# Routed experts of a decoder block: duplicates decided at once with bf16 one-hots and paid by token matmuls in three phases, all U gathers ahead of the V gathers

**Profile.** One profiled execution on the slowest core, in us unless ns is written; L12 is line 12 of the kernel. 1 busy time (PEld: TensorE's weight loads), 2 busy tenths in 40 slices (PEclk: granted clock), 3 DMA queues, 4 the chain that ended last, 5 costly groups with the idle time before them and its releaser, 6 DMA issues.

```text
span 723.6 us, 6461 instructions; the slowest of 8 cores (716.4 to 723.6 us)
## 1 busy us (share of the span) xinstructions
PE 511.4 (71%) x2508; PEld 220.8 (31%) x2508; DVE 376.2 (52%) x752; ACT 85.0 (12%) x267; POOL 209.6 (29%) x135
## 2 busy tenths in 40 slices
PE   3799999998767677587943036323395878999984
PEld 0122332343212222156623034122241334444321
DVE  0400299321100100219989999999995946583002
ACT  0000010643010010021010013300132011100000
POOL 0000000000000000004384547856788743244500
PEclk9999999999998999878865556555599799989998
DMA  9999999999999999999999999999999999989993
GB/s 269 326 340 344 341 340 346 337 337 346 346 342 341 349 345 342 345 340 339 326 344 340 344 336 326 346 341 340 336 322 342 339 342 322 333 284 289 340 341 144
DMA packets 27444, 238.60 MB, mean 330 GB/s; under 512 B 4667, under 2 KB 4923, under 8 KB 5471
## 3 DMA queue, kind: packets, MB, share of 16 engines
q0 software_dynamic: 18432, 122.10, 49.8%
q1 hardware_dynamic: 8982, 116.09, 47.1%
HBM read 249.78 MB, written 0.52 MB: 346 GB/s over the span
## 4 chain that ended last, share of the span: by engine, by line
DMA 41%; DVE 31%; PE 23%; issue 2%; POOL 2%; ACT 0%; DVEq 0%; SPq 0%; POOLq 0%
DMA ring<-weights 28%; DVE ring L1341 13%; DMA ring<-exp_v,expert_v 9%; PE sc L761 8%; PE z L422 5%; DMA ring<-exp_u,expert 3%; DVE prod L1054 2%; DVE uc L1055 2%; PE z L705 2%; DVE hot_a L1220 2%; DVE claims L1226 2%; PE yps L717 1%; PE z L472 1%; POOL ring L388 1%; PE sc L676 1%
## 5 line engine op out<-in xcount | busy, mean ns | idle before, releaser
L388 POOL DMA_INDIRECT ring<-exp_u,expert x64 | 120.7, 1886 | 281.5 <-DVE expert L1209 207.0
L1341 DVE SCALAR_TENSOR_TENSOR ring<-ring,x 128x2048 f32<-128x2048 f32 x64 | 143.8, 2285 | 10.9 <-DMA ring<-exp_u,expert 10.6
L761 PE MATMUL sc<-ring,spread 128*64 128x512 f32 x512 | 126.8, 639 | 20.6 <-DMA ring<-exp_v,expert_v 20.6
L392 POOL DMA_INDIRECT ring<-exp_v,expert_v x64 | 87.4, 1366 | 71.3 <-PE sc L761 47.0
L422 PE MATMUL z<-ring,xT 128*64 128x512 f32 x384 | 91.7, 615 | 14.9 <-DMA ring<-weights 14.9
L761 PEld LDWEIGHTS sc<-ring,spread 128*64 128x64 f32 x512 | 35.6, 145 | 97.9 <-issue 64.3
L676 PE MATMUL sc<-claims,hot_a 128*128 128x128 f32 x128 | 23.0, 363 | 48.6 <-DVE claims L1226 48.6
L422 PEld LDWEIGHTS z<-ring,xT 128*64 128x64 f32 x384 | 26.5, 141 | 65.9 <-issue 43.8
L705 PE MATMUL z<-table,hot_at 128*128 128x256 f32 x128 | 39.6, 451 | 8.5 <-ACT z L912 8.5
L422 PE MATMUL z<-ring,mT 128*64 128x512 f32 x128 | 34.1, 681 | 15.3 <-DMA ring<-weights 14.6
L717 PE MATMUL yps<-posts,hot_a 128*128 128x64 f32 x128 | 20.1, 331 | 24.6 <-DVE posts L1313 24.6
(11 more groups left out here) (256 smaller groups left out, 556.7 us busy)
## 6 DMA issues: line engine op xcount, KB each, us to landing
ring<-weights SPq DMA_DIRECT2D x54, 2048.0 KB, 37.0
xT<-x_t SPq DMA_DIRECT2D x1, 1152.0 KB, 14.3
ring<-exp_u,expert POOLq DMA_INDIRECT x64, 20.7
ring<-exp_v,expert_v POOLq DMA_INDIRECT x64, 19.3
out<-y SPq DMA_DIRECT2D x2, 256.0 KB, 2.7
xT<-x_t SPq DMA_DIRECT2D x1, 384.0 KB, 3.4
par<-params SPq DMA_DIRECT2D x1, 272.0 KB, 20.4
con<-consts SPq DMA_DIRECT2D x1, 172.0 KB
```

The costliest lines, as they stand in the source:

```text
L388: pool.indirect_dma_start(ring[n % RING][:, :], None, exp_u, bass.IndirectOffsetOnAxis(ap=expert[:, unit, k:k + 1], axis=0)).then_inc(gath ...
L392: pool.indirect_dma_start(ring[n % RING][:, :], None, exp_v, bass.IndirectOffsetOnAxis(ap=expert_v[:, unit, k:k + 1], axis=0), bounds_chec ...
L761: m = pe.matmul(sc[T * e:T * e + T, b, :], spread[:, unit, k, :], w[:, c:c + B], start=False, stop=last)
L1341: dve.scalar_tensor_tensor(out=row, in0=row, scalar=1.0, in1=x2[:].rearrange("p c f -> p (c f)"), op0=ALU.mult, op1=ALU.mult, accum_out=hi ...
```

**Starting point.**

- time, median of 3 runs: 723.27 us (721.35 to 724.11)
- profiled execution, its own time: 725.45 us
- its span, slowest core: 723.6 us
- spans of the 8 cores: 716.4 to 723.6 us
- TensorE matmul busy: 511.4 us (71%)
- VectorE busy: 376.2 us (52%)
- GpSimd busy: 209.6 us (29%)
- moved by DMA: 238.60 MB, mean 330 GB/s

**Computes.**

```python
def _peer_chunk(xc, w_peer_q, sub_keys_1, sub_keys_2, expert_u, expert_v):
...
    v1, i1 = lax.top_k(s1, TOPK)
    v2, i2 = lax.top_k(s2, TOPK)
...
    best, pos = lax.top_k(cand, TOPK)
    eidx = jnp.take_along_axis(cidx, pos, axis=-1).reshape(C, PEER_HEADS * TOPK)
    g = jax.nn.softmax(best, axis=-1).reshape(C, PEER_HEADS * TOPK)
    u = expert_u[eidx]
    h = jnp.einsum('cd,ced->ce', xc, u, preferred_element_type=jnp.float32)
    a = (jax.nn.gelu(h, approximate=False) * g).astype(xc.dtype)
    return jnp.einsum('ce,ced->cd', a, expert_v[eidx])
```

**Change tried.** The claims of a unit go into four sums, one for each group of four picks; a sum in which two claims met is dropped, and the largest of the 16 sums of an expert names its owner. Every pick whose owner has a larger name leaves its V row out, so that three and more picks of one expert share one row too. The one-hots are bf16, laid out with the pick innermost, and names are split into two bf16 parts; ScalarE makes the weighted claims. The decision is made once, for all units, ahead of the first V gather. The gates are then moved to the owners by matmuls for each token, three bf16 parts of the gate, in three phases (unit 0, unit 1, units 2 and 3), and ScalarE writes them straight into `spread`. In TILES all 64 U tiles stand in front of the 64 V tiles.

```diff
-HALVES = 2
-LOOKS = TOPK // 2
+CLASH = CLAIM + PICKS
+GROUPS = 4
+PER = TOPK // GROUPS
+PICKED = UNITS * TOPK
+PHASES = ((0, 1), (1, 2), (2, 4))
+SPAN = 2 * TOPK
+LOTS = 4
+LOT = T // LOTS
+ALONE = 64
 ABSENT = 1 << 20
...
-    seq = u[0] + u[1] + u[2]
-    for k in range(TOPK):
-        seq += [u[3][k], v[0][k]]
-    return seq + v[1] + v[2] + v[3]
+    all_u, all_v = sum(u, []), sum(v, [])
+    seq = all_u[:ALONE]
+    for i in range(PICKED - ALONE):
+        seq += [all_v[i], all_u[ALONE + i]]
+    return seq + all_v[PICKED - ALONE:]
...
-                if k == 0:
-                    pool.wait_ge(expert_ready if kind == "u" else expert_v_ready, unit + 1)
+                if k == 0 and kind == "u":
+                    pool.wait_ge(expert_ready, unit + 1)
+                elif tile == ("v", 0, 0):
+                    pool.wait_ge(expert_v_ready, 1)
                 pool.wait_ge(*freed(n))
...
                 for k in range(TOPK):
-                    c = NKEY * (unit // 2)
-                    m = pe.matmul(sc[:, 0, c:c + NKEY], hot_a[:, k, :], claims[:, k, :], start=unit % 2 == 0 and k == 0,
-                                  stop=unit % 2 == 1 and k == TOPK - 1)
+                    c = NKEY * (k // PER)
+                    pe.matmul(sc[:, unit % 2, c:c + NKEY], hot_a[:, :, k], claims_hi[:, k, :], start=k % PER == 0, stop=False)
+                    m = pe.matmul(sc[:, unit % 2, c:c + NKEY], hot_a[:, :, k], claims_lo[:, :, k], start=False,
+                                  stop=k % PER == PER - 1)
                 m.then_inc(claimed, 1)
...
+                pe.wait_ge(rq_t_ready, min(unit + 2, UNITS))
+                for group in range(GROUPS):
+                    n = GROUPS * unit + group
+                    if n >= 2:
                         pe.wait_ge(first_t_ready, n - 1)
-                    for q in range(4):
-                        m = pe.transpose(tr[:, group % 2, P * q:P * q + P], hot_a[:, 4 * group + q, :], ident)
+                    for q in range(PER):
+                        m = pe.matmul(tr[:, group % 2, P * q:P * q + P], hot_a[:, :, PER * group + q], ident_b[:, :],
+                                      start=True, stop=True)
                     m.then_inc(first_turned, 1)
...
+            def look_up(n):
...
-                    pe.wait_ge(keys_read, UNITS - 1)
+                pe.wait_ge(first_t_ready, n + 1)
+                for q in range(PER):
+                    for part in range(2):
+                        m = pe.matmul(z[:, n % 2, NKEY * q:NKEY * q + NKEY], hot_at[:, n // GROUPS, PER * (n % GROUPS) + q, :],
+                                      table[:, part, :], start=part == 0, stop=part == 1)
+                m.then_inc(looked, 1)
+
+            def turn_slots(dst, src, done):
+
+                for e in range(2):
+                    lo, hi = T * e, T * e + T
+                    m = pe.matmul(dst[lo:hi, :], src[lo:hi, :], con[lo:hi, K_IDENT + lo:K_IDENT + hi], start=True, stop=True)
+                m.then_inc(done, 1)
+
+            def turn_owners():
+
+                pe.wait_ge(owner_ready, 1)
+                pe.wait_ge(keys_read, UNITS)
+                turn_slots(yps[:, 0:T], owner[:, :], owner_turned)
+
+            def turn_coefs(phase):
+
+                pe.wait_ge(coef_ready, phase + 1)
+                pe.wait_ge(keys_read, UNITS)
+                turn_slots(misc[:, T * phase:T * phase + T], coef[:].rearrange("p u k -> p (u k)"), coef_turned)
+
+            def post(phase, lot):
...
+                n = LOTS * phase + lot
...
+                for i in range(LOT):
+                    for part in range(3):
+                        m = pe.matmul(z[:, n % 2, span * i:span * i + span], hot_p[lot][:, :, i],
+                                      posts[part][:, 0:span, LOT * lot + i], start=part == 0, stop=part == 2)
                 m.then_inc(posted, 1)
...
 
...
-            turn_first(0)
-            look_up(0, 0, LOOKS)
-            post(0)
+                turn_first(unit)
+            for n in range(UNITS * GROUPS):
+                look_up(n)
+            turn_owners()
+            pe.wait_ge(sums_out, UNITS)
...
+            turn_coefs(0)
+            for lot in range(LOTS):
+                post(0, lot)
+            beside = {(0, 0): lambda: turn_coefs(1), (1, 0): lambda: turn_coefs(2)}
+            for phase in (1, 2):
+                for lot in range(LOTS):
+                    beside[phase - 1, 4 + 2 * lot] = lambda phase=phase, lot=lot: post(phase, lot)
...
+                        pe.wait_ge(spread_ready, LOTS * min(unit + 1, len(PHASES)))
...
+            def name_claims(unit):
+
+                act.wait_ge(second_ready, unit + 1)
+                if unit:
+                    act.wait_ge(claimed, unit)
+                for k in range(TOPK):
+                    act.activation(claims_hi[:, k, :], hot_b[unit][:, :, k], ACT.Copy, scale=float(CLAIM + P * (TOPK * unit + k)))
+                act.activation(claims_lo[:, :, :], hot_b[unit][:, :, :], ACT.Copy, scale=con[:, K_PART:K_PART + 1])\
+                    .then_inc(claims_ready, 1)
+
+            def claims_out(unit):
+
+                act.wait_ge(claimed, unit + 1)
+                act.activation(claim_sums[unit][:, :], sc[:, unit % 2, :], ACT.Copy).then_inc(sums_out, 1)
+
...
+                name_claims(unit)
+                claims_out(unit)
+                for group in range(GROUPS):
+                    act.wait_ge(first_turned, GROUPS * unit + group + 1)
+                    act.activation(hot_at[:, unit, PER * group:PER * group + PER, :].rearrange("p k s -> p (k s)"),
+                                   tr[:, group % 2, :], ACT.Copy).then_inc(first_t_ready, 1)
+
+            def sum_up(n):
+
+                act.wait_ge(look_cut, n + 1)
+                for q in range(PER):
+                    k, c = PER * n + q, NKEY * q
+                    m = act.activation(z[:, n % 2, c:c + NKEY], z[:, n % 2, c:c + NKEY], ACT.Copy, accum_out=found[:, k:k + 1])
+                m.then_inc(look_read, 1)
+
...
+                    spread_out(phase, lot)
...
@@ -1217,120 +1300,100 @@
 
             def one_hot(dst, unit, half):
 
-                return dve.tensor_tensor(dst[:, :, :], con[:, K_COUNT:K_COUNT + NKEY].unsqueeze(1).to_broadcast([P, TOPK, NKEY]),
...
+                return dve.tensor_tensor(dst[:, :, :], count_rows[:, :, :],
+                                         half_id[:, unit, half, :].unsqueeze(1).to_broadcast([P, NKEY, TOPK]), ALU.is_equal)
 
             def claim(unit):
...
+                    dve.wait_ge(first_turned, GROUPS * unit)
+                else:
+                    dve.wait_ge(counts_ready, 1)
                 one_hot(hot_a, unit, 0).then_inc(first_ready, 1)
-                weighed_claims(unit, names(unit), claims_ready)
...
+                one_hot(hot_b[unit], unit, 1).then_inc(second_ready, 1)
+
+            def merge(unit):
+
+                dve.wait_ge(sums_out, unit + 1)
+                bank = claim_sums[unit][:, :]
+                dst = bank if unit else best_sums[:, :]
+                link(dve.scalar_tensor_tensor(out=dst, in0=bank, scalar=CLASH - 0.5, in1=bank, op0=ALU.is_lt, op1=ALU.mult))
+                if unit:
+                    link(dve.tensor_tensor(best_sums[:, :], best_sums[:, :], bank, ALU.max))
+
+            def make_table():
+
+                link(dve.tensor_reduce(top[:, :], best_sums[:].rearrange("p (g b) -> p b g", g=GROUPS), AX, ALU.max))
+                link(dve.tensor_copy(table[:, 0, :], top[:, :]))
+                dve.tensor_tensor(table[:, 1, :], top[:, :], table[:, 0, :], ALU.subtract).then_inc(table_ready, 1)
+                link(dve.memset(coef[:, :, :], 0.0))
+
+            def cut(n):
+
+                dve.wait_ge(looked, n + 1)
+                bank = z[:, n % 2, :].rearrange("p (q b) -> p q b", q=PER)
+                first = PER * (n % GROUPS)
+                dve.tensor_tensor(bank, bank, hot_b[n // GROUPS][:, :, first:first + PER].rearrange("p b q -> p q b"), ALU.mult).then_inc(look_cut, 1)
+
+            def decide():
+
+                all_names = con[:, K_SLOT:K_SLOT + PICKED]
+                dve.wait_ge(look_read, UNITS * GROUPS)
+                dve.tensor_tensor(owner[:, :], found[:, :], all_names, ALU.max).then_inc(owner_ready, 1)
+                dve.tensor_tensor(guest[:, :], found[:, :], all_names, ALU.is_gt)
+                link(dve.scalar_tensor_tensor(out=eid[:, :].rearrange("p (u k) -> p u k", u=UNITS), in0=half_id[:, :, 0, :],
+                                              scalar=float(NKEY), in1=half_id[:, :, 1, :], op0=ALU.mult, op1=ALU.add))
+                dve.scalar_tensor_tensor(out=expert_v[:, :], in0=guest[:, :], scalar=float(ABSENT), in1=eid[:, :],
...
+            def name_owners():
+
+                dve.wait_ge(owner_turned, 1)
+                link(dve.tensor_copy(owner_i[:, 0, :], yps[:, 0:T]))
```

(212 more changed lines are left out.)

226 lines of the change are left out of this document (58 added, 168 removed).

**Effect.** Slower: a run takes 2.5% more time than it did.

The changed kernel took 740.54 us (median of 4 runs, 739.88 to 741.89), the kernel before 723.06 us beside it: a ratio of 1.0246, 95% interval 1.0222 to 1.0271. It is slower. The profiled execution took 741.89 us, its span was 740.1 us on core 7 (725.3 to 740.1 us over the cores).

The account below looks back on a forecast made before the run. Memory traffic was taken to bound the kernel: 723.3 us, less 5.5 us for bytes, less 6 us of dry time given back, plus 3 us of dry DMA, gave about 715 us, range 706 to 728 us.

Parts of the forecast that it names:

- Two things count: Whole kernel: memory traffic bounds it, so only bytes moved and time with DMA engines dry matter; forecast about 715 us.
- 3 us of net gain: Dry time overall: 6 us given back at 630 to 670 us, against 3 us of dry DMA charged.
- Bytes, 5.5 us for 220 more rows left out: V gathers: 1,700 rows left out, 220 more than before, saving 5.5 us at 8 KB a row and 340 GB/s.
- 6 us of dry time given back at 630 to 670 us: V stage: bf16 look-ups moved ahead of the V tiles free TensorE of f32 look-ups and posts, giving back 6 us.
- 3 us of dry DMA for the decision: U stage: VectorE's one decision within the first 32 U tiles nearly exhausts the ring's 43 us cover, costing 3 us.
- the 32nd U tile consumed near 485 us: U stage: with half-cost one-hots, 16 cuts, four merges and ScalarE waits, tile 32 moves from 467.7 to about 485 us.
- The rival in the prediction, 730 us: U stage: dear bf16 one-hots or cuts waiting across engines put VectorE 15 us further behind, DMA dry; slower had 0.20.

**Why the prediction was wrong.**

The prediction was 715 us, 706 to 728 us, with 0.68 for faster. The kernel took 740.5 us where the kernel before took 723.1 us. "Dry time" below is time in which the DMA engines had nothing to move, (1 - DMA share) x length of a stretch.

**The main cause.** The DMA engines run dry in the stage of the U gathers, because the slots of the ring, which every transfer needs, come free too late. On the slowest cores the dry time from 340 to 700 us grew by 24.3 us, the fewer bytes gave back 8.1 us, and the spans differ by 16.5 us. All of the 24.3 us lies between 340 and 540 us. Two things hold the slots.

- *The chain of claims stands between TensorE's projections.* The U gathers start in slots that the last weight tiles still hold. The claims of a unit now wait for ScalarE, which writes the names into the one-hots (16 small operations, 5.2 us, and one of 1.9 us; before, VectorE did it in 4.3 us); then come 32 bf16 matmuls and 16 transposes, all ahead of the next unit's projection. On the slowest core the last projection ended at 386.8 us instead of 366.8 us; from 370 to 380 us the DMA share was 0.22. VectorE was drawn in, since it waits 8.3 us at a time for exponentials that stand behind the next projection's copy. With only the projections put ahead of the claims the ratio to the kernel before was 1.0064 instead of 1.0231, each beside the kernel before on its own chip, and the mean dry time of the eight cores 11.7 instead of 23.7 us: about 12 of 17 us.
- *The decision of all units is packed into the first 28 U tiles on VectorE.* After the one-hots of the last unit VectorE waits 7.0 us for the sums of its claims. Then come 16 cuts (a cut multiplies looked-up sums with a one-hot), one ahead of each U tile, and then the work that names the owners and builds the posts, the matmul operands that move the gates. For VectorE to free a slot GpSimd waited 10.7 us before its gather at 432 us and 8.0 us before that at 498 us, and around both the DMA engines ran dry (shares of 0.35 from 430 to 440 us and 0.78 from 490 to 500 us). With the projections ahead and, beside it, two U tiles for each cut, four instead of two ahead of the last merge of sums, and the work on owners and posts behind 44 instead of 28 U tiles, the ratio was 0.9935 and the mean dry time 6.4 us: the work was the same, the order was not.

**Step by step.**

- *"Two things count: bytes, and time in which the DMA engines run dry."* Right: on the slowest cores the two add up to 16.2 us of the 16.5 us by which the spans differ. What went wrong is the size and even the sign of the second: 3 us of net gain was forecast, 24.3 us of loss came.
- *Bytes, 5.5 us for 220 more rows left out.* Right in kind, too small in size: between the slowest cores it was 337 rows, 2.76 MB, 8.1 us at 340 GB/s, and in the mean of the eight cores 2.96 MB, 8.7 us. (220 rows of 8 KB are 5.3 us at that rate, not 5.5.) The estimate of 1,700 left-out rows was taken from a uniform draw, which repeats about 1,740 times; 1,816 were left out on the slowest core. Picks repeat more than a uniform draw.
- *6 us of dry time given back at 630 to 670 us.* Missed. It was read from core 1 alone, which had 4.6 us of dry time there. The other seven cores had 0.4 to 1.4 us, and one of them, core 0, spanned 723.4 us against 723.6 us, so there was next to nothing to give back. On the slowest core the DMA share was 0.81 at 650 to 670 us after the change, 3.8 us of dry time, and from 640 to 700 us it had 4.8 us, as much as core 1 before. The f32 look-ups left TensorE's V stage, but two phases of posts came in, each of 192 matmuls, 3.2 to 3.5 us for 48 of them there.
- *3 us of dry DMA for the decision.* This is the term that failed: in the U stage, from 340 to 540 us, the dry time grew by 24.3 us on the slowest cores and by 20.3 us in the mean of eight. It was argued from VectorE alone, as an amount of work against the cover of the ring. The forecast had the 32nd U tile consumed near 485 us; it was at 504.3 us on core 7. One cut took 1.07 us, the like multiply of before 0.69 us, and after 340 us VectorE waited 28.8 us for ScalarE and TensorE before it could make the table of names (5.4, 8.1, 8.3 and 7.0 us); the forecast named waits for ScalarE, but gave them no size of their own.
- *Nothing on the weight tiles.* The forecast never asked who frees the slots for the first U gathers. It was TensorE's projections, and the diff puts a new wait of TensorE on ScalarE right ahead of them. That missing question alone is about 12 us. The mechanism and not only a size was missing here: the wait of TensorE on ScalarE is in no term and in no rival of the forecast.
- *The rival in the prediction, 730 us: one-hots as dear as f32 ones, or cuts that wait on each other.* The direction was right, the mechanism only in part. The one-hots did halve (1.22 us against 2.28 us), and the cuts did not wait on each other; but VectorE did fall further behind, 19 us behind the forecast at the 32nd U tile, and the DMA engines did run dry for it.

The Trainium skill, page "VectorE: DVE Perf Modes", section "The perf-mode tier table (the rule you actually need)", gives 1224 ns for a bf16 and 2293 ns for an f32 `tensor_tensor` of 2048 elements. The trace agrees: 1224 ns for the one-hot `hot_a` now, 2284 ns before.

**What was ruled out.** With the gather order of before the kernel stayed at a ratio of 1.0195 (1.0134 to 1.0255), so placing all U gathers in front is not the cause. With ScalarE's exponentials moved ahead, so that VectorE's two waits of 8 us for them go, 1.0133 was measured (1.0096 to 1.0169), not the 16 us that these waits would be worth if they were the loss. With the high part of the claims on VectorE, 4.9 us more work for it and less for ScalarE, 1.0115 was measured: VectorE's load by itself does not set the time. The posts beside the V tiles do not set the end: the reordered kernel that keeps them is at 0.9935.

**What stays open.** The kernel with both reorderings still has 2.0 us more mean dry time than the kernel before, most of it at 400 to 450 us, and is 0.65% faster, about 5 us, where 8.7 us of fewer bytes were to be had. It stretches the decision in three places at once, the wait for the last claims, the cuts and the work on owners and posts; what each is worth was not tried apart, nor the stretched decision without the projections ahead. Its dry time is 17 us below that of the changed kernel on the same chip and its time 22 us; the other 5 us were not traced.

**What to carry to other kernels.**

When a transfer-bound stage passes through a ring, ask of every slot which engine frees it, and look in the diff for a new wait ahead of that release: an in-order engine that does side work between its main steps passes each delay of a helper engine on to the transfers. Making side work cheaper (bf16 one-hots of 1.22 instead of 2.28 us) gained nothing here, as it also became a longer chain through three engines. Put the main steps first and the side work behind them, and spread one-time work so that the consumer of the ring stays within the ring of the transfers.

**What the runs showed of the hardware.**

- The same multiply of a PSUM bank of 512 f32 with a one-hot in SBUF, bf16 in both kernels, took 691 ns before, with the one-hot's columns side by side, and 1068 ns now, where it reads every sixteenth bf16 element (32 bytes apart). ScalarE's 128-element copies with the same spacing took 421 ns each. The claim matmuls show it on TensorE: behind one with its 128 bf16 columns of claims side by side the next started 0.09 us later, behind one with the columns 32 bytes apart 0.24 us later (granted clock 0.50); laying the high part out like the low part, as in the run that moved it to VectorE, made a unit's 32 matmuls 2.5 us longer. The Trainium skill, page "SBUF — State Buffer", section "Door 1: The DMA port swizzle (why `[64,N]` ≈ `[32,N]`)", says that each access that crosses to a new line of 16 bytes costs extra; the direction agrees in all three, and no run here shows that the lines are the cause.
- One post matmul, a 128x128 bf16 weight and 16 columns, took about 65 ns at the lower clock level of 1.2 GHz (192 of them in 12.4 us at a granted clock of 0.50) and about 67 ns at the upper level of 2.4 GHz (48 in 3.2 us at 0.92 to 1.00): the clock made no difference to this chain. With 32 columns it took 72 to 74 ns at the upper level (48 in 3.4 to 3.5 us).
